# Second layer's first weight pieces loaded and split earlier, in a two-layer trunk of mixers and routed experts

## What was changed

The second layer's first four weight pieces (the group of `w_in` for the convolution) are all loaded without the wait for the last gathered rows, which now stands ahead of the second group. ScalarE makes their four high parts at the end of the first layer's experts, where it made one. VectorE makes the first low part at the end of the first layer, behind the late adds, where it made it behind the row scalings of the second layer. VectorE makes the first `last_y` ahead of the read of `extra` and not inside each branch.

```diff
--- before.py
+++ after.py
@@ -73,7 +73,7 @@
 Y_BANK = (6, 0)
 D_BANK = 0
 AHEAD = 4
-HI_AHEAD = 1
+LO_AHEAD = 1
 SUM_FREE = ((2, 3, 4, 5, 6, 7), (0, 1))
 TILES = E + EXTRA
 OVER_ROW = ZERO_ROW + P
@@ -467,7 +467,7 @@
                 n = l * PIECES_L
                 for g in range(len(GROUPS)):
                     for j in range(PIECES_GROUP):
-                        if l and g == 0 and j == 1:
+                        if l and g == 1 and j == 0:
                             sp.wait_ge(yc_in[TT - 1], 32 * l)
                         load(sp, n, t[f"w_in{g}"][l, j], 2 * GROUPS[g][1])
                         n += 1
@@ -1218,9 +1218,6 @@
                          (lambda tt: sc.wait_ge(x_moe, TT * (l - 1) + tt + 1)))
                 if l == 0:
                     sc.wait_ge(gain_in, gains(0))
-                else:
-                    for j in range(HI_AHEAD, AHEAD):
-                        hi(sc, n0 + j)
                 for j in range(4):
                     norm_hi(2 * l, (2 * j, 2 * j + 1))
                     if l == 0:
@@ -1356,7 +1353,7 @@
 
                 def next_hi():
                     if l + 1 < DEPTH:
-                        for j in range(HI_AHEAD):
+                        for j in range(AHEAD):
                             hi(sc, (l + 1) * PIECES_L + j)
 
                 with sc.If(extra > 0):
@@ -1749,14 +1746,12 @@
                 norm_rows(2 * l, (lambda tt: add_sum(l - 1, tt)) if l else (lambda tt: None))
                 if l == 0:
                     ve.wait_ge(gain_in, gains(0))
-                else:
-                    lo(ve, n0)
                 for j in range(4):
                     norm_lo(2 * l, (2 * j, 2 * j + 1))
                     if l == 0:
                         lo(ve, n0 + j)
-                    elif j + 1 < AHEAD:
-                        lo(ve, n0 + j + 1)
+                    elif j + LO_AHEAD < AHEAD:
+                        lo(ve, n0 + j + LO_AHEAD)
                 if l == 0:
                     ve.wait_ge(chan_t, 1)
                     V.tensor_copy(chan[:].rearrange("p l h v -> p (l h v)"), ps[:, 4, 0:4 * VECS]).then_inc(chan_set, 1)
@@ -1917,11 +1912,16 @@
                         ve.wait_ge(w_used, l * PIECES_L + PIECES_MIX + FIRST)
                         for k in range(LAST):
                             last_hot(k)
+                last_y(l, 0)
                 ve.wait_ge(ovx_set, l + 1)
                 extra = ve.value_load(ovx[0:1, EXTRA:EXTRA + 1], min_val=0, max_val=EXTRA)
 
+                def next_lo():
+                    if l + 1 < DEPTH:
+                        for j in range(LO_AHEAD):
+                            lo(ve, (l + 1) * PIECES_L + j)
+
                 with ve.If(extra > 0):
-                    last_y(l, 0)
                     last_y(l, 1)
                     for tt in range(TT):
                         add_late(l, tt)
@@ -1944,13 +1944,14 @@
                     V.memset(ps[:].rearrange("p a n -> p (a n)"), 0.0).then_inc(O.y_set, 1)
                     ve.wait_ge(O.y_set, 2 * EXTRA + 1)
                     ve.wait_ge(O.xg_in, 16 * (EXTRA + TT * TOPE))
+                    next_lo()
                 with ve.Else():
-                    last_y(l, 0)
                     add_late(l, 0)
                     add_late(l, 1)
                     last_y(l, 1)
                     add_late(l, 2)
                     add_late(l, 3)
+                    next_lo()
             norm_rows(2 * DEPTH, lambda tt: add_sum(DEPTH - 1, tt))
```

## What the kernel has to compute

```python
for l in range(DEPTH):            # DEPTH = 2, x is (1, 512, 1024) float32
    h = rmsnorm(x, norm1_g[l])
    proj = h @ w_in[l]
    q, k, v, qi, ki, wi, pool_in, conv_in = split_columns(proj)
    ...
    y_a = dsa_attention(q, k, v, qi, ki, wi)     # top-128 keys per query, 8 heads
    y_b = pool_mixer(pool_in, pool_w[l], pool_scale[l])
    y_c = conformer_conv(conv_in, ...)
    x = x + jnp.concatenate([y_a, y_b, y_c], axis=-1) @ w_out[l]
    h2 = rmsnorm(x, norm2_g[l])
    x = x + hier_moe(h2, ...)     # 16 experts of hidden size 512, two of them for each token
return rmsnorm(x, final_g)
```

## Where the time went without the edit

| | |
|---|---|
| median of 3 runs | 1150.12 us (1145.06 to 1151.41) |
| time of the profiled execution | 1145.06 us |
| its span | 1143.2 us |
| TensorE (PE) busy | 1094.6 us, 96% of the span |
| VectorE (DVE) busy | 548.2 us, 48% |
| ScalarE (ACT) busy | 298.7 us, 26% |
| GpSimd (POOL) busy | 203.0 us, 18% |
| DMA | 284.28 MB, mean 249 GB/s |

### Its profile

The page is one execution under the profiler, slowest core; times in us unless marked ns, Lnnn a source line. Parts: engine busy times, 40 slices in busy tenths (PEclk is TensorE's granted clock), DMA queues, the critical chain, the costliest instruction groups (busy, mean ns, idle before and its releaser), DMA issues. The chain is left out here.

```text
span 1143.2 us, 27593 instructions
## 1 busy us (share of the span) xinstructions
PE 1094.6 (96%) x12160; PEld 856.5 (75%) x12160; DVE 548.2 (48%) x1249; ACT 298.7 (26%) x572; POOL 203.0 (18%) x277
## 2 busy tenths in 40 slices
PE   8999998999899999999899999989989999999995
PEld 7875886688679777897488678747877988789853
DVE  5997997436311111110679889863352012110117
ACT  6234338523000010000342341584320000100003
POOL 4300000000323333221300000000013333233221
PEclk9999999999999999999999999999999999999998
DMA  9732211156889999999844132013398799999994
GB/s 352 260 132 89 78 38 56 38 202 252 336 299 332 403 402 403 405 403 405 332 158 118 49 94 90 19 38 138 120 362 311 266 398 403 403 402 403 405 375 176
DMA packets 87657, 284.28 MB, mean 249 GB/s; under 512 B 11889, under 2 KB 11953, under 8 KB 87521
## 3 DMA queue, kind: packets, MB, share of 16 engines
q1 hardware_dynamic: 71040, 237.60, 55.0%
q0 software_dynamic: 16480, 44.75, 10.9%
HBM read 259.23 MB, written 23.07 MB: 247 GB/s over the span
## 5 line engine op out<-in xcount | busy, mean ns | idle before, releaser
L1709 DVE SCALAR_TENSOR_TENSOR arena<-ps,gslot,arena 128x128 f32<-128x128 f32 x96 | 27.8, 345 | 405.9 <-ACT arena L1170 371.4
L791 PE MATMUL ps<-raw,arena 128*32 128x256 f32 x2784 | 163.9, 385 | 7.0 <-DVE arena L1702 6.6
L791 PE MATMUL ps<-arena 128*32 128x256 f32 x2880 | 167.5, 379 | 0.9 <-DMA arena<-in_w_gu 0.5
L791 PEld LDWEIGHTS ps<-arena 128*32 128x32 f32 x2880 | 135.3, 110 | 27.1 <-issue 5.8
L791 PEld LDWEIGHTS ps<-raw,arena 128*32 128x32 f32 x2784 | 123.1, 111 | 42.4 <-issue 9.1
L581 POOL DMA_INDIRECT gain<-h_rows,tab x96 | 94.0, 979 | 270.5 <-DVE arena L1702 219.3
L423 PE MATMUL ps<-a_hi,w_hi 128*128 128x512 f32 (+1 forms) x304 | 121.3, 399 | 2.8 <-DVE w_lo L404 2.1
L425 PE MATMUL ps<-a_hi,w_lo 128*128 128x512 f32 (+1 forms) x304 | 118.7, 390 | 0.0
L424 PE MATMUL ps<-a_lo,w_hi 128*128 128x512 f32 (+1 forms) x304 | 118.7, 390 | 0.0
L1170 ACT ACTIVATE arena<-ps 128x384 f32<-128x384 f32 x32 | 15.7, 491 | 339.4 <-PE ps L791 339.4
L399 ACT ACTIVATE w_hi<-raw 128x1024 fp32r<-128x1024 f32 (+1 forms) x64 | 65.1, 1023 | 131.3 <-PE ps L425 130.5
(11 more groups left out here) (234 smaller groups left out, 1494.7 us busy)
## 6 DMA issues: line engine op xcount, KB each, us to landing
arena<-in_w_gu SPq DMA_DIRECT2D x120, 512.0 KB
raw<-in_w_gu SPq DMA_DIRECT2D x116, 512.0 KB
raw<-in_w_dn SPq DMA_DIRECT2D x68, 512.0 KB
arena<-in_w_dn SPq DMA_DIRECT2D x48, 512.0 KB
raw<-in_w_in SPq DMA_DIRECT2D x40, 512.0 KB
y_rows<-arena POOLq DMA_DIRECT2D x112, 96.0 KB
deep<-in_w_gu SPq DMA_DIRECT2D x20, 512.0 KB, 10.2
raw<-in_w_out SPq DMA_DIRECT2D x16, 512.0 KB
```

The lines of the kernel that those rows point to most:

```text
L791: mm = T.matmul(o, rows, piece[:, :, c * P:(c + 1) * P], start=b == 0, stop=b == 7)
L1709: ins = V.scalar_tensor_tensor(out=slu[:, s, :], in0=hidden(e, 1)[:, s, :], scalar=gslot[:, s, e:e + 1], in1=slu[:, s, :], op0=ALU.mult, o ...
```

## A guess before measuring

The first layer's end was bound by VectorE, gapless from late adds through sums to row scalings, with TensorE waiting. Before 1150.1 + 1.2 moved subtraction + 0.5 allowance for read and branches = 1151.8 us, range 1147.5 to 1156.0.

## Measured

The kernel now needs 0.9% more time.

The changed kernel took 1157.24 us in the median of 5 runs (1156.69 to 1162.03), the kernel before 1150.12 us (1144.75 to 1151.41). The ratio is 1.009, with a 95% interval of 1.0061 to 1.0118: slower, by 7 to 14 us. By the medians the change costs 7.1 us, or 0.6%. The profiled execution of after took 1160.03 us and has a span of 1157.9 us, 14.7 us over that of before. That is more than the usual distance, as the profiled execution of before (1145.06 us) is one of its fastest.

The account below looks back on a forecast made before the run.

Parts of the forecast that it names:

- the price of the read and the branch: VectorE, between the first late low part and the late adds, both layers: exposed count read and branching, 0.5 us in all.
- the 0.60 us of slack: VectorE's idle time before the second late low part, said to take up part of the count read and branching.
- The three further pieces: 1.5 MB of w_in beside the last gathers: expected to fit, with the four copies ending before the first sum is squared.
- The moved low part: VectorE, first layer's end, between late adds and sums: the subtraction costs its whole 1.22 us and delays all that follows.
- The removed copies: ScalarE behind the last root: three weight copies, 2.94 us, not on the path; ScalarE still waited 0.46 us for transposes.
- The way to slower: Pieces push the last gathers back about 3.9 us, on top of moved subtraction and branches: about 1157 us; slower 0.12.

## Review

### Why the prediction was wrong

The prediction was no change, 1151.8 us; the change made the kernel slower, by 0.6% in the medians (1157.24 us against 1150.12 us) and by 0.9% in the ratio over all executions.

**The main cause is an exposed jump on VectorE.** The change puts VectorE's first `last_y` (the first low parts of the last experts' outputs) ahead of the read of the overflow count and the branch. The branch then stands right ahead of the late adds, which add the gathered rows to x. It jumps past the body for overflow tiles, which is not executed and by the kernel's loops has over two hundred instructions, to the path that is taken, and VectorE did nothing for 6.18 us in the first layer and 5.37 us in the second. In the kernel before, the same jump ran in the 5.63 us in which VectorE waited for ScalarE ahead of `last_y`, and cost nothing. Made alone, this reordering gave a ratio of 1.0072 (1.0048 to 1.0096) of the 1.009 of the whole change; with this reordering undone and nothing else, the changed kernel was at 1.0014 (0.9989 to 1.0038).

**The step that failed: the price of the read and the branch.** The prediction saw that they would now stand between the first low part and the late adds, in both layers, and put 0.5 us in all on them, as an allowance with no row behind it. Made alone, the reordering that exposes them cost about 8 us by the ratio (0.72% of the 1147.36 us of the kernel before that it was timed with), and 9.6 us in the two stretches of its trace: sixteen times the allowance or more. The trace of before held no price, since the jump was hidden there, but it held a size to go by: 5.63 us of idle time ahead of the first `last_y`, in which read, compare and jump took place. A range that goes by it, 5.6 us less the 0.60 us of slack, twice, would have reached 10 us. It is no strict bound: exposed, the gap was 6.18 us in the first layer, more than the wait that had held it.

**What in it takes the time.** With the two branch bodies swapped, so that the taken path follows the compare, only 0.28 us stayed behind the first `last_y`; 3.70 us and 1.72 us came up at the end of the path, where the jump then was. The read of the count is not in the gap either: in the changed kernel it started at 554.4 us, took 0.55 us and had ended before `last_y` did, at 555.15 us. The Trainium skill, in "Runtime: NRT & Kernel Launch", section "Instruction fetch mechanics", says that a taken branch to a target outside the instructions already held has to wait for these to be fetched by DMA; these gaps agree in so far as they follow the jump and not the compare. The fetch itself is not shown: the instruction queues moved one to three packets in each gap, the profile doesn't say for which engine, and they move such packets in stretches without a jump too. "Advanced Engine Details and Errata" of the Trainium skill, section "Control Flow Timing", gives about 108 ns for a compare-and-branch; the 0.28 us with no jump taken is in keeping with that, the gaps of 3.70 to 6.18 us are not that instruction's own time.

**The second cost of the gap is small.** While VectorE stood, TensorE finished what it had and waited 4.24 us and 3.44 us for the low parts. Its granted clock then was 0.50 (1.2 of 2.4 GHz) from 567 to 572 us, and the matmuls of the expert sums followed each other in 0.43 us for 0.23 us. That passed beside the late adds, and VectorE never waited for these sums. The clock was back at 1.00 from 574 us on. It was 0.50 a second time from 580 to 586 us, after three microseconds in which TensorE was busy for 0.00, 0.39 and 0.46 us, and this time over the transposes ahead of the projection: the last 18 of one kind took 4.28 us where before it was 3.83 us, and the 16 behind them 2.83 us for 1.95 us. In the kernel before, the only stretch at 0.50 there was from 572 to 575 us, about half as long. The kernel with the reordering alone has both stretches too (its transposes took 4.29 and 2.91 us); how the second follows from the gap isn't shown. It is worth at most the 0.65 us by which the way from the last row scaling to the first projection matmul grew, out of 7.37 us for the whole stretch.

**The three further pieces: expected to fit, and they didn't quite.** With loads and high parts early and nothing else, the kernel was at 1.0035 (1.0011 to 1.0058). VectorE waited 1.49 us for the last gathered rows, which share the DMA with the pieces, and 1.36 us for ScalarE, whose four copies, each waiting for its piece, and table load ended 1.3 us after the first sum. The prediction had taken 0.47 of DMA share between 561 and 563 us as room, but in the changed kernel the first of the four pieces is issued at 554.96 us, and the DMA share was 0.99 to 1.02 in every stretch from 555 to 563 us. In the changed kernel both waits are hidden behind the jump, so they add little to it.

**The moved low part: right in the changed kernel.** The prediction said that the subtraction costs its whole 1.22 us, between late adds and sums without idle time on either side. From the first late add to the first sum the changed kernel took 12.30 us, the kernel with the reordering alone 11.17 us: 1.13 us, and ScalarE waited 3.42 us for that first sum. In the changed kernel with `last_y` put back into the branches the term can't be found: there ScalarE, with its four copies and table load, was itself not ready to square before about 571.6 us, when the first sum ended as well; the subtraction ran beside that. That kernel was not slower (1.0014) than the same one without the moved subtraction (1.0035).

**The removed copies: right.** Taking three high parts (2.94 us) from ahead of the first activation copy brought nothing, as TensorE's transposes came last there; the wait for them went from 0.46 us to 3.96 us.

**The way to slower** that the prediction named, the last gathers pushed back by the whole transfer of the three pieces, was given about 1157 us, which is where the time ended. That is luck: the delayed gathers, put at 3.9 us, measured 1.49 us, and the branches, put at 0.5 us, about 8 us. By its own terms it is also mis-added: 1150.1 + 1.2 + 0.5 + 3.9 is 1155.7 us. And the range ended at 1156.0 us, under the 1157 us given for this way, though slower had a chance of 0.12.

**What stays open.** How the length of the stall comes about wasn't isolated. It was 1.72 us where the DMA share was 0.04 and 3.70 to 6.18 us where it was 0.66 to 1.02, which fits a fetch that shares the DMA, but the jumps also differ in kind, target and distance. That a fetch is what fills the gap isn't shown. The bodies were swapped in one execution only, and whether the swap gains time is open. A ratio of 1.0014 doesn't tell whether the changed loads are worth anything with the order put back.

### What to carry to other kernels

A jump over a long body can cost its engine microseconds (1.72 to 6.18 us here) and shows in no busy time; here it was free while it ran inside a wait of 5.63 us that was there anyway. So before an instruction is moved across a runtime branch, ask in which idle time the branch ran, and take that idle time as a first estimate of its price, in each layer that runs it; the exposed gap can be somewhat longer (6.18 us here). For early loads, look at the DMA share where they are issued and move (0.99 to 1.02 here), and not only a few microseconds later in the kernel before (0.47).

### What the runs showed of the hardware

A runtime branch on VectorE with a body of over two hundred instructions between it and its target: 4.39 to 6.18 us between the last instruction ahead of it and the first at its target (four cases, in two kernels), and the read of the count had ended before the gap began. With the bodies swapped, so that the branch falls through: 0.28 us or less (two cases). The jump over the same body at the end of the taken path: 3.70 us with the DMA share at 1.01, 1.72 us with it at 0.04, as the stretches of the kernel with swapped bodies show:

```profile
571.20:574.90 3.70, 0.02 (x1) 0.94 1.01 396
...
1140.40:1142.20 1.80, 0.08 (x1) 1.00 0.04 9
```

Here the columns are the length of the stretch, VectorE's busy time, the granted clock of TensorE, the DMA share and GB/s.
